# The last expert's return products in an encoder trunk: high and low parts in place of native fp32

## The edit

The last expert's output is written twice by ScalarE, as yh (fp32r) and as ye (fp32); VectorE writes yl = ye - yh (fp32r). The one-hot matrix becomes fp32r. TensorE multiplies it with yh for all four blocks, and then accumulates the products with yl. The tiles yh and yl take the places of tiles that are no longer used then. One wait of TensorE, for GpSimd's blanking of unused columns, goes.

```diff
+        yh = at("yh", [CAP, D], e_at[0], F32R)
         xe = moe("xe", [CAP, D])
         xeT = [moe(f"xeT{n}", [128, KT, 128], F32R) for n in range(2)]
+        yl = at("yl", [CAP, D], e_at[0], F32R)
         sil = moe("sil", [CAP, FF])
...
-        hot = moe("hot", [CAP, NBK * 128])
+        hot = moe("hot", [CAP, NBK * 128], F32R)
...
-                pool.drain().then_inc(s_blank, 1)
+                pool.drain()
...
                             for c in range(2):
-                                A(ye[:, c * 512:(c + 1) * 512], PS[0:CAP, 4 + c, :], ACT.Copy,
+                                h = slice(c * 512, (c + 1) * 512)
+                                if last:
+                                    A(yh[:, h], PS[0:CAP, 4 + c, :], ACT.Copy, scale=gateT[:, NE - 1:NE])
+                                A(ye[:, h], PS[0:CAP, 4 + c, :], ACT.Copy,
                                   scale=gateT[:, NE - 1:NE] if last else gateT[:, bass.ds(e, 1)]).then_inc(s_y, 1)
...
+                def y_lo(c):
+
+                    dve.wait_ge(s_y, l * 32 + 30 + c + 1)
+                    h = slice(c * 512, (c + 1) * 512)
+                    V.tensor_tensor(yl[:, h], ye[:, h], yh[:, h].bitcast(F32), ALU.subtract).then_inc(s_yl, 1)
+
...
                         if s == 23 and last:
+                            for c in range(2):
+                                y_lo(c)
                             add_back(0)
...
-                pe.wait_ge(s_blank, l + 1)
...
-                def back(t, c):
-
+                def back(t, c, part, first):
+
+                    return nc.tensor.matmul(PS[:, 2 * t + c, :], hot[:, t * 128:(t + 1) * 128],
+                                            part[:, c * 512:(c + 1) * 512], start=first, stop=not first)
+
+                for c in range(2):
                     pe.wait_ge(s_y, l * 32 + 30 + c + 1)
-                    nc.tensor.matmul(PS[:, 2 * t + c, :], hot[:, t * 128:(t + 1) * 128], ye[:, c * 512:(c + 1) * 512],
-                                     start=True, stop=True).then_inc(s_unit, 1)
-
+                    for t in range(NBK):
+                        back(t, c, yh, True)
                 for t in range(NBK):
                     for c in range(2):
-                        back(t, c)
+                        pe.wait_ge(s_yl, l * 2 + c + 1)
+                        back(t, c, yl, False).then_inc(s_unit, 1)
```

More of the change, by code:

```diff
@@ L439, in build @@
         s_idx = sem("s_idx")
-        s_blank = sem("s_blank")
         s_ga = sem("s_ga")
@@ L444, in build @@
         s_y = sem("s_y")
+        s_yl = sem("s_yl")
         s_sca = sem("s_sca")
```

## What the kernel has to compute

```python
def expert_choice_ffn(h, w_router, wg, wu, wd):
    ...
    cap = max(1, EC_CAPACITY * N // N_EXPERTS)
    gate, idx = lax.top_k(aff.T, cap)
    xe = hf[idx]
    hid = jax.nn.silu(jnp.einsum('ecd,edf->ecf', xe, wg)) * jnp.einsum('ecd,edf->ecf', xe, wu)
    ye = jnp.einsum('ecf,efd->ecd', hid, wd) * gate[..., None].astype(h.dtype)
    out = jnp.zeros_like(hf).at[idx.reshape(-1)].add(ye.reshape(-1, D))
    return out.reshape(B, S, D)

def trunk(x, p, weights):
    ...
        x = x + expert_choice_ffn(rmsnorm(x, norm_ffn[i]), w_router[i], w_gate_e[i], w_up_e[i], w_down_e[i])
        x = x + jax.nn.sigmoid(rmsnorm(x, norm_ple[i]) @ w_ple_gate[i]) * (p[i] @ w_ple_proj[i])
```

## The kernel as it stood

| what | value |
|---|---|
| median of 3 runs | 2780.65 us (2778.7 to 2783.65) |
| profiled execution, its own time | 2779.03 us |
| its span | 2777.2 us |
| mean granted TensorE clock | 0.993 of full speed |
| TensorE matmul (PE) busy | 2710.1 us, 98% |
| VectorE (DVE) busy | 1997.2 us, 72% |
| ScalarE (ACT) busy | 1617.1 us, 58% |
| GpSimd (POOL) busy | 330.5 us, 12% |
| chain that ended last | PE 74%, issue 13%, DVE 6%, DMA 2%, ACT 1% |

### Its profile

The page is one execution under the profiler, slowest core; times in us unless marked ns, Lnnn a source line. Parts: engine busy times, 40 slices in busy tenths (PEclk is TensorE's granted clock), DMA queues, the critical chain, the costliest instruction groups (busy, mean ns, idle before and its releaser), DMA issues.

```text
span 2777.2 us, 47142 instructions
## 1 busy us (share of the span) xinstructions
PE 2710.1 (98%) x16720; PEld 2313.7 (83%) x16720; DVE 1997.2 (72%) x2633; ACT 1617.1 (58%) x2313; POOL 330.5 (12%) x313
## 2 busy tenths in 40 slices
PE   8999999999899999999999999999998999999998
PEld 8998888888688888887899988888887888888877
DVE  4138884676589999888541488755856999999985
ACT  4323345353588888888442233453535888888874
POOL 1021000033101111110010300000431111111100
PEclk9999999999999999999999999999999999999999
DMA  6112132275699999999330221222747999999991
GB/s 199 39 52 73 56 88 85 60 214 186 231 358 385 385 385 383 384 385 367 116 101 27 65 73 54 87 81 78 223 161 263 364 386 385 384 385 385 385 345 54
DMA packets 309806, 605.11 MB, mean 218 GB/s; under 512 B 20092, under 2 KB 140956, under 8 KB 309536
## 3 DMA queue, kind: packets, MB, share of 16 engines
q1 hardware_dynamic: 297696, 564.01, 56.3%
q0 software_dynamic: 11968, 39.15, 5.5%
HBM read 546.45 MB, written 56.62 MB: 217 GB/s over the span
## 4 chain that ended last, share of the span: by engine, by line
PE 74%; issue 13%; DVE 6%; DMA 2%; DVEq 2%; ACT 1%; SPq 0%; POOLq 0%; POOL 0%; ACTq 0%
PE PS L2011 19%; PE PS L2013 19%; PE PS L2012 18%; PE PS L2040 12%; PE PS L1991 3%; DMA raw<-in_w_down_e 2%; DVE wlo L1388 1%; DVE flo L1393 1%; PE PS L2301 1%; DVE rA L1517 1%; DVE s L1507 1%; PE PS L2255 0%; DMA xe<-h_rows,idxT 0%; PE PS L2220 0%; PE PS L2169 0%
## 5 line engine op out<-in xcount | busy, mean ns | idle before, releaser
L1388 DVE TENSOR_TENSOR wlo<-raw,whi 128x1024 fp32r<-128x1024 f32 (+2 forms) x872 | 1023.2, 1214 | 349.6 <-ACT whi L898 340.8
L898 ACT ACTIVATE whi<-raw 128x1024 fp32r<-128x1024 f32 (+2 forms) x872 | 893.9, 1047 | 311.8 <-PE PS L2013 284.1
L2040 PE MATMUL PS<-hT,fhi 128*128 128x512 f32 (+1 forms) x2048 | 451.4, 342 | 2.9 <-DVE flo L1393 1.3
L2011 PE MATMUL PS<-whi,xeT 128*128 128x512 f32 x1024 | 404.3, 395 | 2.5 <-DVE xeT L1398 2.5
L2013 PE MATMUL PS<-whi,xeT 128*128 128x512 f32 x1024 | 400.8, 391 | 0.0
L2012 PE MATMUL PS<-wlo,xeT 128*128 128x512 f32 x1024 | 400.6, 391 | 0.0
L2011 PE MATMUL PS<-whi,hT 128*128 128x432 f32 (+1 forms) x960 | 361.4, 376 | 1.7 <-DVE hT L1398 1.4
L2012 PE MATMUL PS<-wlo,hT 128*128 128x432 f32 (+1 forms) x960 | 356.4, 371 | 0.0
L2013 PE MATMUL PS<-whi,hT 128*128 128x432 f32 (+1 forms) x960 | 356.4, 371 | 0.0
L2040 PEld LDWEIGHTS PS<-hT,fhi 128*128 128x128 f32 x2048 | 316.6, 189 | 47.2 <-issue 3.7
L2040 PE MATMUL PS<-hT,flo 128*128 128x512 f32 (+1 forms) x1024 | 264.3, 339 | 0.0
(11 more groups left out here) (317 smaller groups left out, 3565.2 us busy)
## 6 DMA issues: line engine op xcount, KB each, us to landing
raw<-in_w_gate_e SPq DMA_DIRECT2D x256, 512.0 KB, 11.3
raw<-in_w_up_e SPq DMA_DIRECT2D x256, 512.0 KB, 11.0
raw<-in_w_down_e SPq DMA_DIRECT2D x256, 512.0 KB, 11.6
raw<-in_w_in SPq DMA_DIRECT2D x64, 512.0 KB, 4.3
raw<-in_w_in SPq DMA_DIRECT2D x48, 432.0 KB, 5.0
gate_logits<-raw SPq DMA_DIRECT2D x32, 384.0 KB, 2.7
gate_logits<-fout SPq DMA_DIRECT2D x32, 384.0 KB, 2.7
gates<-gate_logits SPq DMA_DIRECT2D x32, 384.0 KB, 5.6
```

The lines of the kernel that those rows point to most:

```text
L898: A(whi[slot % SPLIT][:, 0:w], raw[slot][:, 0:w], ACT.Copy).then_inc(s_hi, 1)
L1388: V.tensor_tensor(wlo[j % SPLIT][:, 0:w], raw[j % slots][:, 0:w], whi[j % SPLIT][:, 0:w].bitcast(F32), ALU.subtract).then_inc(s_lo, 1)
L2011: nc.tensor.matmul(out, x[0], w[0], start=first, stop=False)
L2040: m = nc.tensor.matmul(PS[:, bb, 0:(t1 - t0) * 128], w[wn], x[xn](t0, t1), start=first and p == 0, stop=last and p == 2)
```

## Forecast, written ahead of the run

A ScalarE, TensorE and VectorE chain in the gap after each layer's last expert sets the time; VectorE's later-starting string adds 1.5 us per layer, 3 us in two layers, giving 2783.6 us, between 2780 and 2787.5 us.

## Timing with the edit

About level: a run takes 0.14% more time than it did.

| what | before | after |
|---|---|---|
| median of 22 runs each | 2781.68 us | 2785.77 us |
| lowest to highest | 2778.7 to 2784.83 us | 2782.77 to 2788.13 us |
| ratio after to before, 95% interval | | 1.0014 [1.0008, 1.002] |
| profiled execution, its own time | 2779.03 us | 2784.1 us |
| its span | 2777.2 us | 2782.3 us |

What follows compares the result with a forecast made beforehand.

Steps and rivals of the forecast that it cites:

- fixed VectorE string: Gap before the next normalisation: two adds 1.3, weight split 1.2, two adds 1.3 us, ending near 2695.5 instead of 2694.0 us.
- The signal for the second half of the output: ScalarE's copies of ye in the gap: signal moves from 1.26 to about 2.45 us behind the start, 2690.7 us.
- The first add: VectorE, tile 0: both halves ready near 2691.7 to 2691.9 us, where the first add began at 2690.19 before.
- The two subtractions: Added on VectorE in the gap: two of 96x512, about 0.6 us each by half of the weight split's 1.22 us.
- The one-pass products: TensorE's return products: 8 one-pass at 0.24 us pitch replace 4 native ones of 0.93 us each.
- Faster products: TensorE's return products in the gap: they do not shorten the VectorE string, only start it later.
- The prediction's other case: Tile 1's products release the second add: 1.8 us saved against 1.2 us of copies, 0.6 us per layer, 2779.4 us.
- The removed wait for the blanking: TensorE's wait for GpSimd's blanking of unused columns: covers work long done and gives nothing.

## Afterwards

### Why the prediction was right

The forecast was 3 us slower (2783.6 us), by 1.5 us in each layer, in the gap between the last expert and the next normalisation. Measured were 3.9 us (2.2 to 5.6) and a median of 2785.77 us. In the traces the gap, counted from the first ScalarE copy of the last expert's output to the first transpose of tile 0, grew by 1.37 us in each layer, from 7.27 to 8.64 us. The restart behind it, up to the first transpose of tile 2, became 0.23 us shorter. So the mechanism and its size in the gap were right. That the whole kernel's time fits is a weaker sign and in part luck: the interval is wide, and of the 2.2 us by which the median lies above the forecast, 1.0 us comes from the starting time, since the median of before was 2780.65 us in 3 runs and 2781.68 us in 22.

The main cause of the outcome in the gap: two more ScalarE copies stand ahead of the return products, and VectorE's subtractions behind them, so that a fixed VectorE string (add of tile 0, low part of one weight tile, called the weight split here, and add of tile 1) starts later and ends 1.37 us later, in both layers. Its second add ends 7.15 us behind the first copy (2692.14 to 2699.29) instead of 5.78 (2688.22 to 2694.00). With the two copies to ye left out and all else of the change kept, the gap fell from 8.64 us to 7.62 and 7.48 us, so the copies hold most of it. The clock stayed higher there too (0.89 and 0.96 over the gap, 0.73 and 0.72 with the whole change), but the products stood on the changed kernel's chain of waits for only 0.98 us, so the clock can hold little of this. With the subtractions and the low products left out and the copies kept, it was 7.95 us. The two parts (1.0 to 1.2 and 0.7 us) come to more than 1.37 us, and need not add up, since the products became faster at the same time.

- The signal for the second half of the output was forecast near 2.45 us behind the first copy; the fourth copy ended at 2.41 us (2694.55 against 2692.14). Right.
- The first add was forecast to start at 3.5 to 3.7 us; it started at 3.53 us. Right.
- The two subtractions were forecast at about 0.6 us each; they took 0.69 us each. The Trainium skill, in "VectorE: DVE Perf Modes", section "The TRN2 errata", gives (N+151)/0.96 ns for an fp32 tensor_tensor add, and 691 ns measured at 512 elements. The trace of this subtraction agrees, with 687 to 689 ns.
- The one-pass products were forecast at a pitch of 0.24 us. The four low products started 0.23 to 0.26 us apart in both layers; the two of a high pair, behind a pause, 0.33 to 0.34 us. In layer 1 the clock fell among the low ones (they took 1.37 us together, 1.17 us in layer 0), and the gap was 8.64 us in both, so the clock did not set it in the changed kernel.
- Faster products were said not to shorten the VectorE string. Right: on the chain of waits they shrank from 3.71 to 0.98 us while the gap grew. In the kernel before, moving the weight split away from between the adds cut the gap by 0.47 us, so VectorE held up the second add there too, and products alone could not have given their whole saving. The prediction's other case, that tile 1's products would release the second add and the time would fall by 0.6 us per layer, did not come: after the change the split ended last.
- The removed wait for the blanking was said to give nothing. From the conversion of the token indices before the first expert to the first copy after the last, layer 0 took 560.6 us before and 560.0 us after, layer 1 560.6 and 561.5 us. No gain shows; it wasn't run by itself.

What the sum left out is TensorE's clock. In the trace of the changed kernel it takes little: the restart is 0.23 us shorter. But it decides what the parts cost singly: the two copies added to the kernel before, with native products, made the gap 9.2 us, 1.94 us more, and there the clock fell to 1.2 GHz among the products (5.69 us instead of 3.70 us). The whole change has the same two copies and a gap of 8.64 us, so one-pass products, subtractions included, make the gap 0.6 us shorter than native products do behind those copies.

Of the 3.9 us the gaps and restarts of the two traces show 2.28 us. The two traced executions are 5.1 us apart, and most of the rest lies between layer 0's restart and layer 1's gap: 1361.3 us before and 1363.6 us after. The changed kernel with only the weight split moved took 1361.5 us there, so nothing shows that the change lengthens that stretch, and scatter between executions is the likelier reading. What makes up the rest of the 3.9 us in the median is open. The clock may have come back later in other executions than in the traced one: restarts took 10.3 to 11.8 us in the traces of all kernels run here, and of the 22 executions of the changed kernel the 14 with a mean granted clock of 0.990 had a median of 2785.9 us, the 8 at 0.991, with the traced one among them, 2784.0 us. That goes together, but no trace of a slower execution shows where.

### What to carry to other kernels

Where one result passes through ScalarE, TensorE and VectorE with nothing else to run, a faster product is worth only what it takes from the engine that ends last, and a split into high and low parts has to be paid in copies and subtractions: here two copies and two subtractions per layer, 1.37 us more in a gap of 7.27 us. Make first what the next engine needs, and look at what that engine does between its two uses: moving one weight split out of the gap shortened it by 0.5 to 0.6 us in three of four layers (in the kernel before, 0.4 us of it came back in the restart), and leaving out two copies by 1.0 to 1.2 us. Then follow TensorE's granted clock past the gap, since a gain in the gap can be lost in the restart: without the two copies layer 0's gap was 1.0 us shorter and its restart 1.4 us longer.

### What the runs showed of the hardware

In the changed kernel, layer 1, TensorE paused for 1.41 us and 0.41 us, with two one-pass products between the pauses and the others behind. Its granted clock fell to 0.50 between 3 and 4 us behind the first ScalarE copy, while it was still multiplying (stretch, us, busy time of PE, PEld, DVE, ACT and POOL, granted clock, DMA share, GB/s):

```profile
2692.14:2695.14 3.00, 1.27 (x4) 0.78 (x5) 2.21 (x3) 3.00 (x5) 0.00 (x0) 1.00 1.04 388
2695.14:2696.14 1.00, 1.00 (x5) 0.48 (x3) 0.60 (x2) 0.98 (x2) 0.77 (x1) 0.86 1.03 379
2696.14:2704.14 8.00, 3.10 (x13) 2.28 (x12) 7.34 (x11) 4.93 (x10) 0.68 (x1) 0.50 0.70 185
```

In the kernel before, with one pause of 0.83 us and 3.70 us of native products, it stayed at full speed for 6 us:

```profile
2688.22:2694.22 6.00, 3.70 (x8) 1.44 (x8) 4.81 (x8) 5.21 (x9) 1.45 (x1) 1.00 1.06 350
```

The Trainium skill says in "TensorE: Matmul & The Clock Gate", section "What's actually happening", that "the default state is throttled, and activity releases the throttle". The trace of the changed kernel agrees: full speed came back only after the transposes and first products of the restart (granted clock 0.51 from 2704.14 to 2706.14 us, 1.00 from there to 2711.14).

When the clock falls and returns is not a matter of the instructions alone. In the changed kernel with the weight split moved behind the adds, the same instructions took 18.38 us through gap and restart in layer 0 and 19.94 us in layer 1. That is 1.56 us apart, as much as the changes under study.
